# Attention softmax: one reciprocal instruction for two units, and the normalisation one step later

### What does this kernel compute?

```python
# near: 8 heads, a 2-D neighbourhood, with a learned bias
logits = einsum(q, k) * scale + bias
logits = where(mask, logits, NEG_INF)
p = softmax(logits, axis=-1)
o = einsum(p, v)
# window: 8 heads on 2 key heads, |q - k| <= 128, with a sink logit
m = maximum(max(logits), sink)
p = exp(logits - m)
denom = sum(p) + exp(sink - m)
p = p / denom
o = einsum(p, v)
```

### Which lines change?

Even units skip the reciprocal, and the odd unit's instruction inverts two adjacent sums. The semaphore `summed` so counts pairs. The normalisation of a unit moves from step u + 2 to step u + 3.

```diff
     def invert(kind, r, u):
+        if u % 2 == 0:
+            return
         i = u % SN_BUFS
         dve.wait_ge(exped, SN_BUFS + UNITS * r + u + 1)
-        nc.vector.reciprocal(rtotal[:, i:i + 1], total[:, i:i + 1]).then_inc(summed, 1)
+        nc.vector.reciprocal(rtotal[:, i - 1:i + 1], total[:, i - 1:i + 1]).then_inc(summed, 1)
 
     def normalise(kind, r, u):
...
-        dve.wait_ge(summed, UNITS * r + u + 1)
+        dve.wait_ge(summed, NT * r + u // 2 + 1)
...
     def vector(proj, mix):
-        stream(dve, [(NORM_LAG, invert), (0, shift), (NORM_LAG, normalise), (OUT_LAG, results)],
+        stream(dve, [(NORM_LAG, invert), (0, shift), (NORM_LAG + 1, normalise), (OUT_LAG, results)],
                {}, {UNITS + NORM_LAG - 1: lambda: mix.o_low(0)})
```

### What did one profiled run look like?

How to read it: one execution, slowest core, us unless ns; L and a number is a source line. 1 busy time by engine, 2 the same in 40 slices (tenths; PEclk the granted TensorE clock), 3 DMA queues, 4 the chain that set the end, 5 groups by cost and what they waited for, 6 DMA issues and landing times.

```text
span 2184.3 us, 32972 instructions
## 1 busy us (share of the span) xinstructions
PE 2145.8 (98%) x11220; PEld 1777.3 (81%) x11220; DVE 1563.8 (72%) x2861; ACT 1011.9 (46%) x1967; POOL 295.8 (14%) x307
## 2 busy tenths in 40 slices
PE   9999999899999999999999999999999999999998
PEld 7888778688888888878888888888888887888887
DVE  6787775698888688776566668656566588575776
ACT  6545644688898443443333335333333323231343
POOL 2332544453000000011211112000000000000000
PEclk9999999999999999999999999999999999999999
DMA  6878976999753566664545548332323386353544
GB/s 216 258 229 298 315 269 216 282 249 246 218 167 106 188 212 223 219 219 144 199 167 197 179 169 305 119 133 74 125 92 125 109 296 209 115 188 116 181 148 156
DMA packets 247077, 419.33 MB, mean 192 GB/s; under 512 B 13706, under 2 KB 140818, under 8 KB 240416
## 3 DMA queue, kind: packets, MB, share of 16 engines
q1 hardware_dynamic: 233280, 373.47, 52.0%
q0 software_dynamic: 10240, 30.48, 4.6%
q10 hardware_dynamic: 3424, 13.63, 1.9%
HBM read 264.70 MB, written 156.04 MB: 193 GB/s over the span
## 4 chain that ended last, share of the span: by engine, by line
PE 89%; DVE 5%; DMA 3%; issue 1%; ACT 1%; SPq 0%; DVEq 0%; ACTq 0%
PE late_psum L2467 12%; PE late_psum L2468 12%; PE late_psum L2469 12%; PE late_psum L2493 6%; PE late_psum L2495 6%; PE late_psum L2494 6%; PE late_psum L1410 4%; PE late_psum L1387 4%; PE late_psum L978 3%; PE late_psum L980 3%; PE late_psum L979 3%; PE late_psum L1809 3%; PE late_psum L1811 3%; PE late_psum L1810 3%; PE late_psum L1375 2%; PE late_psum L1376 2%
## 5 line engine op out<-in xcount | busy, mean ns | idle before, releaser
L2467 PE MATMUL late_psum<-ff_h,ff_ring 128*128 128x512 f32 x1232 | 479.6, 389 | 1.8 <-DVE ff_acts L2328 1.8
L2469 PE MATMUL late_psum<-ff_h,ff_ring 128*128 128x512 f32 x1232 | 479.3, 389 | 0.0
L2468 PE MATMUL late_psum<-ff_h,ff_ring 128*128 128x512 f32 x1232 | 479.3, 389 | 0.0
L2467 PEld LDWEIGHTS late_psum<-ff_h,ff_ring 128*128 128x128 f32 x1232 | 231.2, 188 | 50.7 <-DVE ff_acts L2328 2.7
L2469 PEld LDWEIGHTS late_psum<-ff_h,ff_ring 128*128 128x128 f32 x1232 | 231.2, 188 | 48.0
L2468 PEld LDWEIGHTS late_psum<-ff_h,ff_ring 128*128 128x128 f32 x1232 | 231.2, 188 | 47.9
L2493 PE MATMUL late_psum<-ff_d,ff_a 128*128 128x512 f32 x616 | 240.0, 390 | 2.1 <-DVE ff_x L2386 1.4
L2495 PE MATMUL late_psum<-ff_d,ff_a 128*128 128x512 f32 x616 | 239.7, 389 | 0.0
L2494 PE MATMUL late_psum<-ff_d,ff_a 128*128 128x512 f32 x616 | 239.7, 389 | 0.0
L2386 DVE TENSOR_TENSOR ff_x<-late_psum,ff_x 128x512 f32<-128x512 f32 x224 | 153.3, 689 | 118.1 <-PE late_psum L2495 117.4
L2286 DVE TENSOR_TENSOR ff_ring<-ff_raw,ff_ring 128x512 fp32r<-128x512 f32 x176 | 132.9, 757 | 100.4 <-ACT ff_ring L2163 100.3
(11 more groups left out here) (211 smaller groups left out, 4157.0 us busy)
## 6 DMA issues: line engine op xcount, KB each, us to landing
acts_scratch<-ff_acts SPq DMA_DIRECT2D x22, 1792.0 KB, 7.6
ff_a<-acts_scratch SPq DMA_DIRECT2D x24, 960.0 KB, 5.0
ff_raw<-in_w_gate SPq DMA_DIRECT2D x44, 512.0 KB, 3.9
ff_raw<-in_w_up SPq DMA_DIRECT2D x44, 512.0 KB, 4.0
ff_d<-down_scratch SPq DMA_DIRECT2D x21, 768.0 KB, 6.8
proj_raw<-in_w_in POOLq DMA_DIRECT2D x14, 1024.0 KB, 8.3
ffn_in_scratch<-mix_h_stage SPq DMA_DIRECT2D x8, 1792.0 KB, 6.2
ff_h<-ffn_in_scratch SPq DMA_DIRECT2D x14, 1024.0 KB, 7.7
```

Source lines behind the costliest of these rows:

```text
L2467: pe.matmul(out_bank, whi[:, k], hhi[:, :, k], start=(k == 0 and not onto), stop=False, skip_group_check=onto)
L2468: pe.matmul(out_bank, whi[:, k], hlo[:, :, k], start=False, stop=False, skip_group_check=onto)
L2469: last = pe.matmul(out_bank, wlo[:, k], hhi[:, :, k], start=False, stop=(k == 3), skip_group_check=onto)
```

### How long did it take before?

| what | value |
|---|---|
| median of 3 runs | 2187.44 us (2186.55 to 2187.72) |
| the profiled execution, its own time | 2186.06 us |
| its span | 2184.3 us |
| busy over the span | PE 98%, DVE 72%, ACT 46%, POOL 14% |
| busy in near rounds, 436 to 476 us | PE 39.42, DVE 35.96, ACT 34.64, POOL 19.94 of 40 us |
| busy in window rounds, 636 to 676 us | PE 38.89, DVE 35.39, ACT 36.26, POOL 2.10 of 40 us |
| normalise (L1335), mean in the near rounds | 0.566 us at 128x480, 0.725 us at 128x384 |
| normalise, mean in the window rounds | 0.419 us at 128x384 |
| reciprocal (L1328), mean | 0.157 us |

### Did it help?

Slower: a run takes 0.73% more time than it did.

The change made the kernel slower: the median went from 2186.99 us (four runs) to 2204.14 us (2201.55 to 2205.43, four runs), a ratio of 1.0073 with a 95% interval of 1.0061 to 1.0086. The profiled execution took 2205.43 us, with a span of 2203.6 us against 2184.3.

What follows compares the result with a forecast made beforehand. The prediction took PE to bound attention while its turns find probabilities normalised. Late last turns in four kinds of 16 groups summed to 28 us, less a little for round edges: 25.6 us more, 2213 us, range 2199 to 2225 us.

Steps and rivals of the forecast that it cites:

- TensorE sets attention's time as long as its probabilities are ready, and VectorE runs behind it inside a group: Attention: PE is the fullest engine only while turns find probabilities normalised; DVE cannot start a group's first shift before its score.
- In window groups with the copy the last turn starts 0.6 us later: Window groups with the results copy: the last turn waits for a normalisation behind the 0.68 us copy, 0.6 us late, 16 groups.
- In window groups without a copy it starts 0.05 us later: Window groups without the results copy: the awaited normalisation ends just after the turn's old start, 0.05 us late, 16 groups.
- In near groups with the copy it starts 0.9 us later: Near groups with the results copy: some 1.1 us late with GpSimd busy, 0.7 estimated without, 0.9 average, 16 groups.
- In near groups without a copy it starts 0.2 us later: Near groups without the results copy: the last turn estimated 0.2 us late, 16 groups.
- 28 us in all, 2213 us forecast: Attention: 16 x (0.6 + 0.05 + 0.9 + 0.2) = 28 us, lowered to 25.6 us more, so 2213 us.
- The 2.4 us that the forecast took off for round edges: Round edges with smaller tiles and the first round's start: a little off the 28 us, leaving 25.6 us.
- A dropped reciprocal frees 0.07 us: DVE in attention: each of 128 removed reciprocals of 0.15 us, partly overlapping its neighbours, takes 0.07 us off.
- The strongest rival, that VectorE paces attention and the shed work would pay: Attention: DVE, 90% busy, paces; 9 us given back, half on the path, about 2183 us; within 0.2%: 0.06, faster: 0.06.

### Why was the prediction right, and what it mis-sized?

The kernel became slower, 2204.14 us from 2186.99, because the last transpose ("turn") of a group of four steps on TensorE now waits for a normalisation that VectorE does one step later, behind one more shift and, in every second group, behind the 0.68 us copy of results. The lag alone, with all reciprocals kept, gave 2208.04 us; paired reciprocals with the normalisation and the copy put back where they stood in VectorE's order gave 2188.41 us, level with 2187.85 us before. That pair of runs shows the main cause.

- *TensorE sets attention's time as long as its probabilities are ready, and VectorE runs behind it inside a group.* Right. The turns' matmuls waited 2.0 us for normalisations before and 19.8 us after, and attention's groups grew by 19.9 us while the span grew by 19.3.
- *In window groups with the copy the last turn starts 0.6 us later.* Right to within 0.06 us: +0.54 us on average over 15. Moving only the copy one step later took the sum over them from +8.14 to +0.30 us. The same move in the kernel before changed nothing in the total (2186.68 us against 2186.51).
- *In window groups without a copy it starts 0.05 us later.* 0.02 us; nearly nothing in either reading.
- *In near groups with the copy it starts 0.9 us later.* This is the term that was mis-sized most: 10.45 us over 16, or 0.65 us each. The 0.9 was an average of one group with GpSimd at work and a guess of 0.7 without it; near round 3, where GpSimd adds no biases, gave 0.47. In the rounds with GpSimd the added time went from 0.3 to 1.8 us by group (one group of the first round took 0.4 us less), with a mean of 0.72, and the group that I had read from grew by 1.17.
- *In near groups without a copy it starts 0.2 us later.* 0.06 us, as 0.96 us over 16. With the copy moved away, those of the three rounds with GpSimd at work did grow, by 5.2 us in all, of which the same move in the kernel before shows 1.4. My reading is that in the change itself the groups with the copy hold TensorE back, which gives VectorE time, so that the copy hides this wait. That link is argued, not isolated.
- *28 us in all, 2213 us forecast.* Too high, mostly by the near terms: the sum had 17.6 us for the near groups, and they gave 11.4; it had 10.4 for the window groups, and they gave 8.5. That is 19.9 in place of 28 in the profiled executions, and 17.2 by the medians. The 2.4 us that the forecast took off for round edges had no working behind it.
- *A dropped reciprocal frees 0.07 us.* Right: from the start of a normalisation to the next shift it is 0.33 us without a reciprocal between them, and 0.41 us with one. With the lag of three in both, 128 fewer of them gave about 4 us by the medians (2208.04 against 2204.14, measured in two sessions) and 1 us by attention's groups in the two traces, both less than the 9 us that they free. That most groups wait for something else is my reading of it.
- *The strongest rival, that VectorE paces attention and the shed work would pay.* It fell. VectorE was 9.8 us less busy and the time went up. With VectorE's order of before, the paired reciprocals gave 1.0006 of the time of before (0.9997 to 1.0016).

Moving the copy alone did not mend everything, and what was left had its own cause. With only the copy moved one step later the kernel took 2193.24 us, and 7.3 of the 8.1 us over before lay in the three near rounds in which GpSimd adds biases. There a normalisation takes up to 1.09 us at 128x384, against 0.42 us in the window rounds, so one shift of extra delay no longer fits. With the normalisation ahead of that shift, in the run of 2188.41 us, those rounds were only 0.6 us over before.

The Trainium skill, page "SBUF — State Buffer", section "SBUF: two separate sides", says that VectorE and GpSimd share a pair of SBUF ports by an exclusive lock that is held for a whole instruction, where the VectorE instruction runs in a two-port mode or has two inputs in SBUF. The changed kernel's trace agrees in kind: in the three near rounds where GpSimd's additions run, the normalisation of 128x384 takes up to 1.09 us, stretched by less than the length of one addition (means of 1.12 us at 128x384 and 1.42 us at 128x512). In near round 3, with the same shapes and no additions, it takes 0.41 to 0.42 us each time. No run here took GpSimd's work away in those rounds, so that the lock is the reason was not isolated.

### What carries over to other kernels?

A lag between two stages on an in-order engine is slack that another engine may be living on: before raising it, find the consumer's last wait in each period and list what will stand ahead of the producer in the new order, rare long instructions (here the copy at every eighth step) above all. If work is to be merged, keep the place of the awaited instruction in the engine's order, and change only what is merged. Read the price from every kind of period, not from one: here the groups with the copy cost 0.5 to 0.7 us on average, the others almost nothing.

### What did the runs show of the hardware that was not expected?

One reciprocal of 128x2 lasts as long as one of 128x1 (mean 157 ns and 155 ns over attention), and in the stream it moves the following shift by only 0.07 us. Ahead of a normalisation that reads its result it holds that one back by 0.20 us. That is more than the two reciprocals of before cost, at 0.07 us each. With half as many, each in front of its reader, VectorE's order of before gained nothing; whether this or TensorE's pace is the reason was not isolated.
